# Input tiles of the SSD layer: three 256-column products per weight block, summed in one half of a PSUM bank

## The edit

For the kinds dt, sB, sC, sx and sz each block is done by three products of 256 columns, all into columns 0 to 255 of the bank. The ACT copy of these jobs is gone, DVE takes the job out with one multiplication of PSUM by rstd, and it makes the waits for a free place that ACT had made. These jobs are listed to end one beat earlier, which moves all work placed by their ends one beat earlier too (the dt rows stay within a beat of where they were).

```diff
+NARROW = ("dt", "sB", "sC", "sx", "sz")
...
-                        self.end[j] = b + (kind not in ("res", "ra"))
+                        self.end[j] = b + (kind not in ("res", "ra") + NARROW)
...
-
-                if k == 0:
-                    e.matmul(o, wh, x, start=True, stop=False)
-                ins = e.matmul(o[:, 0:T], wl, x[:, 0:T], start=False, stop=False, skip_group_check=True)
-                if k > 0:
-                    ins = e.matmul(o, wh, x, start=False, stop=last)
+                if kind in NARROW:
+                    e.matmul(o[:, 0:T], wh, x[:, 0:T], start=k == 0, stop=False)
+                    e.matmul(o[:, 0:T], wl, x[:, 0:T], start=False, stop=False)
+                    ins = e.matmul(o[:, 0:T], wh, x[:, T:2 * T], start=False, stop=last)
+                else:
...
         def ssd(b):
-            for _ in at("dt", b - 8):
+            for _ in at("dt", b - 10):
...
-            for x in at("sx", b):
...
-                half("sx", x)
-            for n in at("sz", b):
-                if n >= 4:
-                    w.wait_ge(sem("s_y"), n - 3)
-                half("sz", n)
...
         def evict(kind, i):
             o = place_of(kind, i)
-            w.wait_ge(sem("half"), evn[(kind, i)])
+            if kind in NARROW:
+                w.wait_ge(sem("big"), S.done(kind, i))
+                w.wait_ge(sem("rstd"), LAYER[kind] + 1)
+                tt(o, out_of(kind, i), rstd, MUL).then_inc(sem("ev"), 1)
+                return
+            w.wait_ge(sem("half"), halfn[(kind, i)])
...
         def evictions(b):
             for kind in EVICTED:
                 for i in at(kind, b - 1):
+                    if kind in NARROW:
+                        place_free(kind, i)
                     evict(kind, i)
```

More of the change, by code:

```diff
@@ L436, in build @@
     evac = []
-    evn = {}
+    evn, halfn = {}, {}
     for kind, i, _ in S.jobs:
@@ L444, in build @@
             evn[(kind, i)] = len(evn) + 1
+            if kind not in NARROW:
+                halfn[(kind, i)] = len(halfn) + 1
             evac.append((sem("ev"), evn[(kind, i)]))
@@ L529, in blocks @@
                 last = k == len(keys) - 1
-                if k == 0:
-                    e.matmul(o, wh, x, start=True, stop=False)
-                ins = e.matmul(o[:, 0:T], wl, x[:, 0:T], start=False, stop=False, skip_group_check=True)
-                if k > 0:
-                    ins = e.matmul(o, wh, x, start=False, stop=last)
+                if kind in NARROW:
[3 more added lines that the diff above has]
+                else:
+                    if k == 0:
+                        e.matmul(o, wh, x, start=True, stop=False)
+                    ins = e.matmul(o[:, 0:T], wl, x[:, 0:T], start=False, stop=False, skip_group_check=True)
+                    if k > 0:
+                        ins = e.matmul(o, wh, x, start=False, stop=last)
                 if last or n == len(S.chunks[c][2]) - 1:
@@ L1091, in ssd @@
                 e.dma_start(scr_c, dtz[q]).then_inc(sem("st_cs"), 16)
-            for _ in at("dt", b - 9):
+            for _ in at("dt", b - 11):
                 use = small["dt"]
@@ L1326, in evict, with place_free @@
             tt(o, o, rstd, MUL).then_inc(sem("ev"), 1)
+        def place_free(kind, i):
+            if kind == "sB" and i:
+                w.wait_ge(sem("x_conv1"), 2 * i - 1)
+            elif kind == "sC" and i:
+                w.wait_ge(sem("x_conv0"), 2 * i)
+            elif kind == "sx":
+                g, k = divmod(i, 4)
+                if k == 0:
+                    w.wait_ge(sem("x_conv1"), 2 * g) if g else None
+                elif k == 3:
+                    w.wait_ge(sem("x_conv0"), 2 * g + 1)
+                else:
+                    w.wait_ge(sem("bc_conv"), 2 * g + k)
+            elif kind == "sz" and i >= 4:
+                w.wait_ge(sem("s_y"), i - 3)
         def evictions(b):
```

## What the kernel has to compute

```python
def ssd_layer(x, w_in, conv_w, conv_b, dt_bias, a_log, d_skip, gnorm, w_out):
    u = x @ w_in                                  # x: 256 x 2048, already normalised
    z, xbc, dt = jnp.split(u, [D_INNER, D_INNER + SSD_CONV_DIM], axis=-1)
    xbc = jax.nn.silu(causal_conv(xbc, conv_w, conv_b))
    ...
    y = ssd_scan(xh, dt, a, bm, cm)
    ...
    return y @ w_out
```

## The kernel as it stood

| | us |
|---|---|
| time, median of 3 (3503.18 to 3504.74) | 3503.55 |
| the profiled execution: its own time / its span | 3501.08 / 3499.3 |
| PE busy in the span | 3435.5 (98%) |
| DVE / ACT / POOL busy | 2730.6 (78%) / 1896.0 (54%) / 1733.5 (50%) |
| 600 to 700 us (ahead of the SSD tiles): PE / DVE busy | 100.00 / 61.78 |
| 900 to 950 us (in the SSD tiles): PE / DVE / ACT busy | 46.85 / 46.09 / 24.84 |
| 950 to 1000 us (in the SSD tiles): PE / DVE / ACT busy | 47.42 / 47.94 / 31.23 |

### Its profile

One profiled execution on the slowest core, in us unless ns is written; L12 is line 12 of the kernel. 1 busy time (PEld: TensorE's weight loads), 2 busy tenths in 40 slices (PEclk: granted clock), 3 DMA queues, 4 the chain that ended last, 5 costly groups with the idle time before them and its releaser, 6 DMA issues.

```text
span 3499.3 us, 52970 instructions
## 1 busy us (share of the span) xinstructions
PE 3435.5 (98%) x19584; PEld 2974.8 (85%) x19584; DVE 2730.6 (78%) x3931; ACT 1896.0 (54%) x2906; POOL 1733.5 (50%) x1473
## 2 busy tenths in 40 slices
PE   8999999999999999999999999999999999999999
PEld 7888888888887888888888888888888888888888
DVE  8769887679899966788888658877688888668874
ACT  6555885455555654765544434444765544444443
POOL 4325772278888822153666306652153666206640
PEclk9999999999999999999999999999999999999999
DMA  5554556555555556544555665566544555665566
GB/s 191 171 163 155 173 180 186 188 192 184 180 175 180 171 174 188 182 144 141 187 187 187 185 189 188 187 184 188 181 145 144 186 186 188 183 191 187 187 184 178
DMA packets 177041, 624.38 MB, mean 178 GB/s; under 512 B 19784, under 2 KB 25616, under 8 KB 175760
## 3 DMA queue, kind: packets, MB, share of 16 engines
q1 hardware_dynamic: 171216, 606.11, 55.0%
q10 hardware_dynamic: 5568, 14.89, 1.1%
HBM read 618.75 MB, written 2.17 MB: 177 GB/s over the span
## 4 chain that ended last, share of the span: by engine, by line
PE 80%; DVE 10%; issue 4%; ACT 3%; POOL 3%; DMA 0%; ACTq 0%; SPq 0%; POOLq 0%; DVEq 0%
PE psG L535 47%; PE psG L533 26%; DVE WL L1284 3%; PE psG L532 3%; ACT WH L776 1%; ACT L796 1%; DVE Et L1577 1%; DVE sdx L1297 1%; PE psM L558 1%; POOL SQ L1766 1%; POOL GV L1916 1%; DVE sds L1326 0%; DVE sdx L1589 0%; DVE sds L1313 0%; DVE Y L1289 0%
## 5 line engine op out<-in xcount | busy, mean ns | idle before, releaser
L535 PE MATMUL psG<-H,WH 128*128 128x512 f32 x5655 | 2017.3, 397 | 0.0
L1284 DVE TENSOR_TENSOR WL<-RAW,WH 128x1024 fp32r<-128x1024 f32 (+1 forms) x1162 | 1521.3, 1309 | 484.5 <-ACT WH L776 482.3
L776 ACT ACTIVATE WH<-RAW 128x1024 fp32r<-128x1024 f32 (+1 forms) x1162 | 1214.3, 1045 | 875.0 <-PE psG L535 856.2
L533 PE MATMUL psG<-H,WL 128*128 128x256 f32 x6032 | 1654.9, 285 | 3.8 <-DVE WL L1284 3.8
L535 PEld LDWEIGHTS psG<-H,WH 128*128 128x128 f32 x5655 | 1065.3, 188 | 235.3
L533 PEld LDWEIGHTS psG<-H,WL 128*128 128x128 f32 x6032 | 1141.9, 189 | 42.8 <-issue 4.8
L535 PE MATMUL psG<-Y,WH 128*128 128x512 f32 x2792 | 987.8, 397 | 0.0
L533 PE MATMUL psG<-Y,WL 128*128 128x256 f32 x2944 | 801.6, 281 | 1.0 <-DVE Y L1289 1.0
L535 PEld LDWEIGHTS psG<-Y,WH 128*128 128x128 f32 x2792 | 524.2, 188 | 119.2
L533 PEld LDWEIGHTS psG<-Y,WL 128*128 128x128 f32 x2944 | 555.3, 189 | 15.3 <-DVE Y L1289 1.3
L1925 POOL TENSOR_SCALAR fou<-fsu,PAR 128x256 f32<-128x256 f32 x88 | 177.9, 2022 | 564.7 <-DVE fsu L1326 564.7
(11 more groups left out here) (360 smaller groups left out, 3534.3 us busy)
## 6 DMA issues: line engine op xcount, KB each, us to landing
RAW<-in_w_up SPq DMA_DIRECT2D x352, 512.0 KB, 3.7
RAW<-in_w_o_in SPq DMA_DIRECT2D x162, 512.0 KB, 3.7
RAW<-in_w_e_in SPq DMA_DIRECT2D x128, 512.0 KB, 3.6
RAW<-in_w_down SPq DMA_DIRECT2D x128, 512.0 KB, 3.5
RAW<-in_w_in SPq DMA_DIRECT2D x112, 512.0 KB, 3.6
RAW<-in_w_o SPq DMA_DIRECT2D x72, 512.0 KB, 3.6
RAW<-in_w_e_out SPq DMA_DIRECT2D x64, 512.0 KB, 4.3
RAW<-in_w_o_out SPq DMA_DIRECT2D x64, 512.0 KB, 4.1
```

Of the source, the lines that this page charges most:

```text
L533: ins = e.matmul(o[:, 0:T], wl, x[:, 0:T], start=False, stop=False, skip_group_check=True)
L535: ins = e.matmul(o, wh, x, start=False, stop=last)
L776: copy = lambda o, i, scale=1.0: e.activation(o, i, ACT.Copy, scale=scale)
L1284: tt(WL_[c % NRAW][:, 0:n], RAW_[c % NRAW][:, 0:n], WH_[c % NW][:, 0:n].bitcast(F32), SUB).then_inc(sem("wl"), 1)
```

## On the chip

The kernel needs nearly the same time, 0.39% less.

The changed kernel takes 3489.97 us (3488.89 to 3490.39), the kernel before 3503.66 us (3503.18 to 3505.22) beside it: a ratio of 0.9961, 95% interval 0.9949 to 0.9973, or 13.7 us.

A forecast was written before the change was run, and what follows sets the result against it. The prediction took TensorE to bound the kernel, in the SSD tiles too, losing time there to waits for DVE's Et. Split 0 us, waits -14 us, beat 0: 3503.5 - 14 = 3489.5, given as 3490 us, range 3479 to 3506.

The forecast's parts named there:

- TensorE bounds the stage, and what it loses is the Et wait: SSD tiles, 900 to 1000 us: TensorE busy 94%; the scan's small products wait 18.9 us in 19 waits for DVE's Et.
- The split of the products costs 0 us: Products per block: three of 256 columns at 0.115 us each take 0.345 us, as before, so 0 us; called the weakest step.
- Three quarters of 18.9 us of waits go, 14 us: DVE in the SSD tiles: additions of 32.2 us go, about 4 us per group, saving three quarters of the Et waits.
- The beat that moves brings nothing by itself: Work list: moving tiles and their users by a beat was counted as no gain by itself.
- ACT is no limit there: ACT in the SSD tiles: loses 81 copies of about 0.37 us, so WH chunks can come sooner; no gain counted.
- The rival, weight loads that no longer hide, at 30 ns per block: TensorE, 1296 blocks: loses 39 us against 14 won, giving 3528 us; slower by over 0.2% had chance 0.15.

## Afterwards

### Why the prediction was right, and where three of its steps missed

**The main cause.** The kernel became 13.7 us faster because DVE has less to do for each tile just ahead of the places where the scan needs it. Before, it made two instructions per tile (add the halves, multiply by rstd); now it makes one. TensorE works through a fixed list, so when DVE is late with the scan's operand Et, all blocks behind it are held up. Three short products with everything else kept as before took 3508.0 us; with DVE's addition gone as well, ACT still making its copy and nothing moved earlier, it was 3492.1, and the Et waits fell from 13.4 us to 1.9. The other way round, a kernel with the short products, no ACT copy and nothing moved earlier took 3493.7 us; a second DVE instruction per tile (a copy from PSUM, the multiplication then in SBUF) brought it to 3507.6 and the waits from 1.9 us back to 13.4. So it was DVE's work and not ACT's copy. The price of the second instruction is not its own length alone: in a stretch where it made TensorE wait, the two WL behind it took 3.26 us against 2.44 without it, and why is open. It was not DVE's total either: at the changed kernel's own beats (a beat is a step of the list, four blocks or about 1.4 us) a second multiplication from PSUM cost nothing (3490.0 us), while copy and multiplication in SBUF cost 6.9 us with less busy time on DVE (394 of 450 us against 404).

**The sum, step by step.** Four kernels, each one step from the last, lead from 3503.01 us, the kernel before beside them (3503.66 beside the changed kernel's own runs), to 3489.97: the three short products alone +4.95 (3507.96); the DVE addition gone, with the ACT copy still there, -15.87 (3492.09); the ACT copy gone +1.65 (3493.74, with ranges that overlap, so nothing shown); the tiles and their users a beat earlier -3.77 (3489.97).

**"TensorE bounds the stage, and what it loses is the Et wait": right.** It was idle 19 us between 700 and 1210 us, nearly all of it in that wait; after, it is busy 510 of 510 us.

**"The split of the products costs 0 us": missed.** The prediction read 0.115 us per short product from two in a row and expected 0.345 us per block. It called that "as before", though its own row gives 0.24 + 0.11 = 0.350 for the old block. In steady flow each short product takes 0.120, a block 0.360 instead of 0.350, and 1296 blocks 13 us. Of these the kernel with the split alone lost only 5.0 us, since its Et waits fell by 7.4. The Trainium skill, "TensorE: Matmul & The Clock Gate", section "LDWEIGHTS (loading the stationary operand)", puts a weight load at its columns divided by 1.2 ns, which is an estimate of 107 ns for 128. By that estimate three loads, 0.32 us, still fit behind three products of 0.360 us. The trace has weight loads busy 48.6 of 50 us after the change and 39.9 before, and no run shows whether the loads or the products themselves set the 0.120 us.

**"Three quarters of 18.9 us of waits go, 14 us": missed on the low side.** All of them went, 20.7 us by the delay ahead of the small products, with about 1.7 us of a lower clock behind one of them. The saving on DVE was also larger than the 32.2 us of the additions. Between 750 and 1200 us the two instructions took 69.9 us and the one now takes 29.2, 40.7 less, since the multiplication of the sds tiles, for example, fell from a mean of about 600 ns to 414. With its tile in SBUF it has a median of 426 ns and goes up to 910; with its tile in PSUM it never goes above 425 (both between 700 and 1210 us). The Trainium skill, "SBUF — State Buffer", section "Who interferes with whom", says that a DVE instruction with two SBUF inputs contends with GpSimd instructions that read SBUF, and one with a single SBUF input doesn't; these two spreads agree, with POOL busy 87% of the stretch, but no run varied POOL's work. The time did not need the tile in PSUM: the kernel at 3492.1 us multiplies in SBUF, 36.3 us over the same 450.

**"The beat that moves brings nothing by itself": missed.** With everything else kept it is worth 3.8 us. The profiled executions are 3.1 apart, 2.7 of them by the first sum products behind the stage, and TensorE is busy 49.0 of 50 us instead of 46.9 between 1200 and 1250 us. With more work on DVE it is worth up to 10.7.

**"ACT is no limit there": right**, by the kernel that kept its copy and took 3492.1 us.

**The rival, weight loads that no longer hide, at 30 ns per block:** the split had a price, but 10 ns per block. The 30 ns came from no row, and that the price is one of loads is not shown.

So it was luck that the forecast of 3490 us fell on the measured time, because two errors met. The products cost 13 us and not 0. The gains were about 25 us and not 14: 20.7 from the waits, about 1.8 that go with the lower clock before, and 2.9 behind the stage, less 0.4 ahead of it. That leaves 12, as much as the profiled executions are apart (11.7).

### What to carry to other kernels

Where one engine waits in many short pieces for another that works without a gap, an instruction taken off the full engine can give back a good part of its own time: additions that had taken 32.2 us on DVE were worth 15.9 us. Once the waits are gone the next instruction is worth nothing (one multiplication from PSUM per tile or two: 3490.0 us both). What counts is the work just ahead of each operand that is waited for, and how early the list asks for it, not the busy total. An operand moved from SBUF to PSUM can shorten a DVE instruction that runs beside POOL (598 ns to 414 here). Read a cost per product from a long undisturbed run of them: 10 ns per block, which two short products in a row did not show, were 13 us over 1296 blocks.

### What the runs showed of the hardware that had not been expected

- Products of 256 columns, each with its own weights, start every 0.120 us in steady flow; 512 and 256 in turn take 0.350 us a pair, for the same 768 columns.
- A standstill of TensorE can cost more than itself. With the wide products put back into the changed kernel, a standstill of 3.4 us was followed by a granted clock of 0.56 for 3.6 us and one of 3.7 us by 0.57 for 3.9 us, while two of 2.2 us had no such fall. Before the change, one of 2.2 us was followed by 0.81 and 0.76 over 8 us, and the five others of 2.1 to 2.2 us by 1.00.
- Making TensorE 13 us faster in this stage, by the wide products put back into the changed kernel, made the kernel 5.3 us slower: four waits for POOL (11.6 us), and the lower clock behind two of them.
